# Two vectors of w_ada in shared tiles of 8 KB rows, half of them summed on TensorE, and tables and gate bias loaded later

## What was changed

Each of the first eight tiles now holds one row of 8 KB in each partition, with both vectors. VectorE takes the even tiles, both vectors in one instruction. For the odd tiles TensorE multiplies the tile by the column of silu(c), repeated over 128 columns (cols), and accumulates in four banks; acc is then added to the same banks through the matrix of ones. GpSimd issues the sixteen loads of the tables once the eighth tile of w_ada has landed, and the two loads of the gate bias after the rope keys have been copied.

```diff
--- before.py
+++ after.py
@@ -149,7 +149,7 @@
 def front_units():
 
 
-    units = [("ada", v, u, "dve") for v in (0, 1) for u in range(4)]
+    units = [("ada01", k, "pe" if k % 2 else "dve") for k in range(KD)]
     units += [("lat", u, "pe") for u in range(2)] + [("lat", 2, ("lat", 1, 1))]
     units += [(n, u, ("pe", (n, 3))[u]) for n in "qk" for u in range(2)]
     units += [("v", u, ("pe", ("v", 1))[u]) for u in range(2)]
@@ -276,6 +276,7 @@
         oT_lo = at("oT_lo", A_MQK + 8 * K, [P, 8, TT * P], F32R)
         gates = at("gates", A_GATE, [P, TT, 2 * D])
         tab = at("tab", A_TAB, [P, NA_H, 6, GRID])
+        cols = at("cols", A_TAB, [P, KD // 2, P])
         acc = at("acc", A_ADA, [P, 2, D])
         tab_back = at("tab_back", A_G3, [P, NA_H, 6, GRID])
         flip = at("flip", A_MQK + 4 * K, [P, P])
@@ -331,7 +332,7 @@
 
         full_f, out_act, out_dve = sem("front_full"), sem("front_act"), sem("front_dve")
         pe_used, ada_used, head_scored = sem("pe_used"), sem("ada_used"), sem("head_scored")
-        x_again = sem("x_again")
+        x_again, cols_made = sem("x_again"), sem("cols_made")
         acc_clear, turned_hi = sem("acc_clear"), sem("turned_hi")
         front_hi, front_lo, front_lo_pool = sem("front_hi"), sem("front_lo"), sem("front_lo_pool")
         csig, sc_made, ms, var, rstd = (sem(n) for n in ("csig", "sc_made", "ms", "var", "rstd"))
@@ -354,6 +355,8 @@
 
         def front_source(name):
             n = name[0]
+            if n == "ada01":
+                return w_ada[0].rearrange("(p k) n -> p k n", k=KD)[:, name[1]:name[1] + 1, 0:2 * D], 1, 2 * D
             if n == "ada":
                 _, v, u = name
                 s = w_ada[0].rearrange("(p k) n -> p k n", k=KD)[:, 2 * u:2 * u + 2, v * D:(v + 1) * D]
@@ -612,6 +615,7 @@
             pool.dma_start(nbc[:, 0:Q_LORA], q_norm_g.to_broadcast([P, Q_LORA])).then_inc(nbc_in, 16)
             pool.dma_start(nbc[:, Q_LORA:], kv_norm_g.to_broadcast([P, KV_LORA])).then_inc(nbc_in, 16)
             rpb = na_rpb[0]
+            arrived(pool, "ada01", KD - 1)
 
 
             for par in range(2):
@@ -619,8 +623,6 @@
                     src = bass.AP(rpb.tensor, rpb.offset + hd * RPB_R * RPB_C + (5 - par) * RPB_C + 16 - GRID,
                                   [[1, GRID], [RPB_C, 6], [1, GRID]])
                     pool.dma_start(tab_back[par * GRID:(par + 1) * GRID, hd], src).then_inc(rpb_in, 16)
-            for tt in range(TT):
-                pool.dma_start(gates[:, tt, :], b_gate.to_broadcast([P, 2 * D])).then_inc(bgate_in, 16)
             pool.wait_ge(con_in, 32)
             seq = [0]
 
@@ -651,6 +653,8 @@
                     drained(pool, "tab", NA_H * 6 * GRID // BANK - 1)
                 pool.tensor_copy(k96[:, tt, :, NOPE:QK], lat[:, tt, Q_LORA + KV_LORA:LAT].unsqueeze(1)
                                  .to_broadcast([P, M_H, ROPE])).then_inc(krope, 1)
+            for tt in range(TT):
+                pool.dma_start(gates[:, tt, :], b_gate.to_broadcast([P, 2 * D])).then_inc(bgate_in, 16)
             for tt in range(TT):
                 drained(pool, "uq", tt, 1)
                 rope(qm[:, tt, :].rearrange("p (h d) -> p h d", d=QK)[:, :, NOPE:QK], M_H, tt).then_inc(qrope, 1)
@@ -999,6 +1003,19 @@
 
             dve.wait_ge(csig, 1)
             link(dve.tensor_tensor(st[:, 16:24], st[:, 0:8], st[:, 8:16], ALU.mult))
+            odd = st[:, 16:24].rearrange("p (k two) -> p k two", two=2)[:, :, 1:2]
+            dve.tensor_copy(cols[:], odd.to_broadcast([P, KD // 2, P])).then_inc(cols_made, 1)
+
+            def first_ada_unit(k):
+
+
+                arrived(dve, "ada01", k)
+                if k == 0:
+                    for i in range(2):
+                        dve.wait_ge(ada_row[i], 16)
+                both = acc[:].rearrange("p v n -> p (v n)")
+                dve.scalar_tensor_tensor(both, unit_at("ada01", k), st[:, 16 + k:17 + k], both, ALU.mult, ALU.add).then_inc(ada_used, 1)
+                dve.wait_ge(ada_used, k // 2 + 1)
 
             def ada_unit(i, u):
 
@@ -1013,7 +1030,7 @@
                     if q == 0:
                         link(ins)
                 ins.then_inc(ada_used, 1)
-                dve.wait_ge(ada_used, 4 * i + u + 1)
+                dve.wait_ge(ada_used, 4 * (i - 1) + u + 1)
 
             def inverse(g, n):
 
@@ -1034,10 +1051,8 @@
                         dve.tensor_tensor(dst, b[:], gain, ALU.mult).then_inc(out_dve, 1)
 
             inverse(0, 2)
-            for u in range(4):
-                ada_unit(0, u)
-            for u in range(4):
-                ada_unit(1, u)
+            for k in range(0, KD, 2):
+                first_ada_unit(k)
             dve.wait_ge(gain_pre_in, 16)
             mod_drain(1)
             dve.wait_ge(rstd, 1)
@@ -1319,7 +1334,7 @@
             def mod(v):
 
                 i = (0, 1, *ADA_LATE).index(v)
-                pe.wait_ge(ada_used, 4 * i + 4)
+                pe.wait_ge(ada_used, 4 * i)
                 for half in range(2):
                     b = open_bank(pe, "mod", v, half)
                     pe.matmul(b[:], ones, acc[:, i % 2, half * BANK:(half + 1) * BANK], start=True, stop=True).then_inc(full_f, 1)
@@ -1333,8 +1348,21 @@
                             ins = pe.transpose(b[:, cc * P:(cc + 1) * P], src[:, tt, (4 * q + cc) * P:(4 * q + cc + 1) * P], ident)
                         ins.then_inc(full_f, 1)
 
-            mod(0)
-            mod(1)
+            def first_mods():
+
+
+                banks = [open_bank(pe, "mod", v, half) for v in range(2) for half in range(2)]
+                pe.wait_ge(cols_made, 1)
+                for k in range(1, KD, 2):
+                    arrived(pe, "ada01", k)
+                    for q, b in enumerate(banks):
+                        ins = pe.matmul(b[:], cols[:, k // 2], unit_at("ada01", k)[:, q * BANK:(q + 1) * BANK], start=(k == 1), stop=False, skip_group_check=True)
+                    ins.then_inc(pe_used, 1)
+                pe.wait_ge(ada_used, 4)
+                for q, b in enumerate(banks):
+                    pe.matmul(b[:], ones, acc[:, q // 2, (q % 2) * BANK:(q % 2 + 1) * BANK], start=False, stop=True, skip_group_check=True).then_inc(full_f, 1)
+
+            first_mods()
             turn_tile("hT", h, h_made, 1)
             for tt in range(TT):
                 for q in range(2):
```

## The program it belongs to

```python
sc = silu(c)                                   # c: (1, 1024)
mod = sc @ w_ada + b_ada                       # w_ada: (1024, 6*1024)
shift_a, scale_a, gate_a, shift_f, scale_f, gate_f = split(mod, 6)
h = rms_norm(x, g_attn_pre) * (1 + scale_a) + shift_a      # x: (256, 1024)
proj = h @ w_in    # neighbourhood q, k, v; MLA latents (q 384, kv 256, rope key 32); gate logits
o_na = neighborhood_attention(q, k, v, na_rpb)             # relative position bias
o_mla = mla_attention(...)
gates = sigmoid(gate_logits + b_gate)
x = x + gate_a * rms_norm((gates_na * (o_na @ w_na_up) + gates_mla * (o_mla @ w_mla_up)) @ w_out)
h = rms_norm(x, g_ffn_pre) * (1 + scale_f) + shift_f
x = x + gate_f * rms_norm(moe_ffn(h))          # top 4 of 32 experts, 384 MB of weights
```

## The kernel as it stood

| | us |
|---|---|
| median of 3 runs | 1442.07 (1441.37 to 1444.43) |
| profiled execution, its time | 1441.92 |
| profiled execution, its span | 1440.0 |
| PE busy in the span | 1272.0 (88%) |
| DVE busy | 446.4 (31%) |
| ACT busy | 306.8 (21%) |
| POOL busy | 211.9 (15%) |
| moved in the span | 470.13 MB, mean 326 GB/s |

### Its profile

One profiled execution on the slowest core, in us unless ns is written; L12 is line 12 of the kernel. 1 busy time (PEld: TensorE's weight loads), 2 busy tenths in 40 slices (PEclk: granted clock), 3 DMA queues, 4 the chain that ended last, 5 costly groups with the idle time before them and its releaser, 6 DMA issues.

```text
span 1440.0 us, 16968 instructions
## 1 busy us (share of the span) xinstructions
PE 1272.0 (88%) x5940; PEld 605.7 (42%) x5941; DVE 446.4 (31%) x486; ACT 306.8 (21%) x407; POOL 211.9 (15%) x334
## 2 busy tenths in 40 slices
PE   0499877786879999999999999999998989999995
PEld 0287665565523434343434343343432334343431
DVE  2653677764313212122121212322222122102123
ACT  1232323343213111111212111211221112011112
POOL 4022232310301010202011111102102101010100
PEclk9699788898589999999999999999999999999998
DMA  9735465545389999999899999999999999997992
GB/s 270 311 121 193 144 202 192 213 161 218 121 342 422 420 360 369 391 363 420 310 389 352 347 352 401 424 421 422 422 422 421 422 422 422 422 356 264 361 396 75
DMA packets 77284, 470.13 MB, mean 326 GB/s; under 512 B 7968, under 2 KB 8112, under 8 KB 27584
## 3 DMA queue, kind: packets, MB, share of 16 engines
q1 hardware_dynamic: 74432, 460.10, 81.5%
q0 software_dynamic: 2816, 9.55, 2.1%
HBM read 466.99 MB, written 2.62 MB: 326 GB/s over the span
## 4 chain that ended last, share of the span: by engine, by line
PE 82%; DMA 6%; DVE 6%; issue 3%; ACT 3%; SPq 0%; DVEq 0%; ACTq 0%
PE bank L1601 35%; PE bank L1615 17%; PE bank L1359 10%; PE bank L1575 6%; PE bank L1659 5%; DMA t_ring<-in_w 3%; DMA t_ring<-in_w_ada 3%; PE bank L1588 1%; PE bank L1630 1%; DVE a_acc L1012 1%; PE bank L1479 1%; DVE t_nmx L1123 1%; PE bank L1643 1%; PE bank L1455 1%; ACT t_ring_lo L423 1%
## 5 line engine op out<-in xcount | busy, mean ns | idle before, releaser
L1601 PE MATMUL bank<-t_ring,a_tok 128*64 128x512 f32 x1216 | 268.9, 595 | 2.0 <-DMA t_ring<-in_w 1.9
L1601 PE MATMUL bank<-a_more_ring,a_tok 128*64 128x512 f32 x1152 | 268.0, 612 | 0.0
L1615 PE MATMUL bank<-t_ring,a_uT 128*64 128x512 f32 x1152 | 254.6, 594 | 5.2 <-DMA t_ring<-in_w 4.4
L1274 DVE TENSOR_SCALAR a_glu<-bank 128x512 f32<-128x512 f32 x64 | 41.8, 689 | 458.7 <-PE bank L1601 458.7
L1601 PEld LDWEIGHTS bank<-t_ring,a_tok 128*64 128x64 f32 x1216 | 87.0, 138 | 178.5 <-issue 178.5
L957 ACT ACTIVATE a_lin<-bank 128x512 f32<-128x512 f32 x64 | 38.2, 597 | 550.0 <-PE bank L1601 544.5
L1615 PEld LDWEIGHTS bank<-t_ring,a_uT 128*64 128x64 f32 x1152 | 81.2, 137 | 164.7 <-issue 163.8
L1601 PEld LDWEIGHTS bank<-a_more_ring,a_tok 128*64 128x64 f32 x1152 | 78.9, 140 | 149.6 <-issue 149.4
L1257 DVE COPY a_ys<-bank 64x1024 f32<-64x1024 f32 x32 | 39.3, 1227 | 185.7 <-PE bank L1615 185.7
L1359 PE MATMUL bank<-t_ring_lo,a_hT 128*128 128x512 f32 (+1 forms) x288 | 91.4, 398 | 3.5 <-DVE a_mT_lo L1061 1.7
L1262 DVE TENSOR_TENSOR a_out_acc<-bank,a_out_acc 128x1024 f32<-128x1024 f32 x32 | 37.7, 1219 | 171.1 <-PE bank L1663 171.1
(11 more groups left out here) (218 smaller groups left out, 1239.7 us busy)
## 6 DMA issues: line engine op xcount, KB each, us to landing
t_ring<-in_w SPq DMA_DIRECT2D x256, 1024.0 KB, 11.0
a_more_ring<-in_w SPq DMA_DIRECT2D x128, 1024.0 KB, 9.1
t_ring<-in_w_ada SPq DMA_DIRECT2D x24, 1024.0 KB, 5.3
t_ring<-in_w_in SPq DMA_DIRECT2D x14, 1024.0 KB, 5.3
t_ring<-in_w_out SPq DMA_DIRECT2D x4, 1024.0 KB, 5.0
a_gates<-in_b_gate POOLq DMA_DIRECT2D x2, 1024.0 KB, 26.2
t_ring<-in_w_na_up SPq DMA_DIRECT2D x2, 1024.0 KB, 4.8
t_ring<-in_w_mla_up SPq DMA_DIRECT2D x2, 1024.0 KB, 4.9
```

What stands on the lines that cost most here:

```text
L1274: dve.tensor_scalar(glu[:, g].rearrange("p (j k q) -> p j k q", j=2, k=2), pairs[:, 0, g], LIMIT, None, ALU.min).then_inc(glu_made, 1)
L1601: ins = pe.matmul(ps[2 * g + c // 2][h * HALF:(h + 1) * HALF], tok[:, g, k, x], w[:, c * BANK:(c + 1) * BANK], start=False, stop=(k == KD ...
L1615: ins = pe.matmul(ps[4 + g][rows * HALF:(rows + 1) * HALF], uT[:, g, 2 * (blk // 2) + k, blk % 2], w[:, k, part * BANK:(part + 1) * BANK], ...
```

## Expected

The prediction took the wait for w_ada to bound the kernel until 53.6 us. Sums at 39.7 instead of 57.4 us save 17.7 us, less 1.5 us given back: 16 us, so 1426 us, range 1420 to 1434.

## Timing with the edit

New time over old: 0.9879, so faster.

| | before | after |
|---|---|---|
| median of 4 runs, us | 1443.16 (1441.37 to 1444.43) | 1425.64 (1424.57 to 1426.16) |
| ratio after to before | | 0.9879, 95% interval 0.9861 to 0.9896 |
| profiled execution: time, span | 1441.92, 1440.0 | 1426.16, 1424.4 |
| PE busy | 1272.0 (88%) | 1290.6 (91%) |
| DVE busy | 446.4 (31%) | 436.5 (31%) |

The account below looks back on a forecast made before the run.

Parts of the forecast that it names:

- Seven tiles at 2.6 us behind the first, last tile at 32 us: w_ada stream: first tile at 12.7 us, seven more at 410 GB/s end at 31 us, plus 1 us for gains.
- VectorE's pass on the seventh tile hides behind the arrival of the eighth: End of the w_ada stream: VectorE's 2.6 us pass on tile 6 adds no time, as tile 7 is still arriving.
- 3.8 us for TensorE's tile and 3.8 us for the four matmuls over acc: After the last w_ada tile: TensorE's two steps of four 512-column matmuls, 3.8 us each, put the sums at 39.7 us.
- The 8 KB rows alone bring little: w_ada loads: longer rows were to gain little, as 410 GB/s was reached without them; no size given.
- 1.5 us given back as the latent tiles come late: After w_ada: sixteen table loads starting at 32 us slow the three latent tiles, costing 1.5 us of the 17.7 us.
- The shift is carried to the end: Rest of the kernel: everything hangs on PE and its producers, so the earlier sums shorten the whole kernel.
- The tables are in time at 67 us: After the 18 us of latent products: tables are needed only near 67 us and should have landed by then.
- the way to a slower kernel (1446 us): Start: moved loads delay latent tiles about 18 us, TensorE's 3.8 us tile pass adds to it; chance of slower 0.03.

## Looking back

### Why the prediction was right

The main cause of the gain: the table loads (1.5 MB in rows of 256 B) and the gate bias (2 MB) no longer share the DMA engines with w_ada, so its eighth tile lands at 33.3 us instead of about 50.6 us. With those loads moved and nothing else, the kernel took 1427.65 us against 1442.58 us before, 14.9 us less; the whole change took off 17.5 us. Put back in front of w_ada one at a time in the changed kernel, the tables cost 14.3 us (1439.92 against 1425.64 us) and the gate bias 5.5 us (1431.17 us); the two do not add up, as with both in front it took 1440.32 us.

The prediction was 1426 us, 1420 to 1434; measured were 1425.64 us. Its steps:

- **Seven tiles at 2.6 us behind the first, last tile at 32 us.** Measured 33.3 us, near by two misses that went opposite ways. The first tile was in use at 11.0 us, not at 12.7 us. The seven behind it took 22.3 us; at 410 GB/s they take 17.9 us, which leaves 4.4 us for the gains still loading, where the sum had 1 us. From 10 to 20 us the queue of w_ada moved 2.43 MB and GpSimd's queue 1.12 MB of gains, in turns; from 26 to 34 us the queue of w_ada, then alone, moved 3.35 MB, 419 GB/s. The rate itself was rightly taken, though not where the prediction says: in the kernel before, gate bias was still loading until about 45 us (1.06 MB between 40 and 50 us), and only from 45 us on was w_ada's queue alone, also at 410 GB/s.
- **VectorE's pass on the seventh tile hides behind the arrival of the eighth.** Held: it ran from 30.9 to 33.3 us. Even with all eight tiles on VectorE it still kept up with the stream, at 2.35 us for each, and the kernel took 1426.35 us, the same within its interval. TensorE's share of the tiles is not what made the gain.
- **3.8 us for TensorE's tile and 3.8 us for the four matmuls over acc.** Measured 3.70 and 3.45 us, but not for the reason given. The row it was read from in the kernel before, x4 and 3.80 us, is one vector's product over acc: two matmuls of 512 columns, each recorded as two instructions. Four matmuls are x8, which at that speed would take about twice as long, some 7 us for each of the two steps. They took half of it as TensorE had been working on earlier tiles and ran at double speed. A count that was half and a speed that was half cancelled out; this step failed. That it was luck is shown by the other runs: with TensorE idle until the end the same eight instructions over acc took 6.43 us, and with gaps of 4.5 us or more ahead of its tiles its pass took 5.51 us. (The forecast's own terms, 32 + 3.8 + 3.8, make 39.6 us, not 39.7 us; measured were 40.5 us.)
- **The 8 KB rows alone bring little.** In the changed kernel they do: the last tile landed at 33.3 us with them and at about 34.1 us with rows of 4 KB. But the reason given, that 410 GB/s was reached without them, misses what they do in company. With the tables in front, they brought the last tile from about 50.6 to 46.0 us, and, with TensorE's half, the kernel to 1440.32 us, 2.3 us better than before.
- **1.5 us given back as the latent tiles come late.** Not so: they were there, and ScalarE waited for TensorE. The sum was near all the same. The lead of 16.9 us at the start of the latent products (66.96 to 50.06 us) shrank to 15.6 us in the span of the profiled executions. 0.6 us of that lies in the latent products, 18.62 against 17.99 us, and the trace shows it as TensorE's speed: 0.43 us from one recorded matmul of 512 columns to the next for the first 4.4 us (3.0 us before), then 0.23 us. 0.4 us more go in the attention and 0.2 us behind it, and no run isolates them. So the give-back was a mechanism that the sum did not have, and that its 1.5 us came near is luck. By the medians the gain was 17.5 us, with an interval from 15 to 20 us, which holds the forecast's 16 us as well.
- **The shift is carried to the end.** Held: what follows is paced by TensorE and by what feeds it, and 15.8 us of the lead are left at 303 us.
- **The tables are in time at 67 us.** Held: their products start at 68.69 us directly behind the latent products. The slump of the transfers, 237 GB/s at 40 to 50 us, falls where nothing waits for it. That answers the way to a slower kernel (1446 us), in which the moved loads would hold up the latent tiles by 18 us: ScalarE's copies of the first two latent tiles ran without a pause and were over at 42.9 us, ahead of hT.

### What to carry to other kernels

Look at the rate of the DMA engines, not only at their busy share: full engines at 250 GB/s in one stretch and at 410 GB/s in another were here the sign of a load in rows of 256 B, and what is wanted first should not have such a load beside it. If two queues must run together, give the urgent one the larger rows: the turns went by packets, and w_ada's last tile gained 4.6 us (by the estimate of 50.6 us) from rows of 8 KB instead of 4 KB. A count in a row is one of instructions: check how many matmuls it stands for, and what the engine did before, ahead of taking its time over.

### What the runs showed of the hardware

- **Turns by packets.** Whenever both queues had work for a whole window, their packet counts agreed within 3%: 337 and 337, 474 and 471, 232 and 231, 230 and 233. The bytes did not: 1.31 against 0.69 MB with rows of 4 KB, 1.68 against 0.47 MB with rows of 8 KB. So a load's cost to its neighbour does not go by its bytes: 1.5 MB of tables held up w_ada for 12.4 us, and 2 MB of gate bias in rows of 8 KB for 5.7 us. By bytes alone, at 410 GB/s, these would be 3.8 and 5.1 us (an estimate). The total rate shows the same: at 20 to 30 us the engines were full in both runs and moved 408 GB/s with the gate bias beside w_ada, and 254 GB/s with the tables. That it is the row length of the tables that does this, and not another property of these loads, is the likely reading, but no run varied it alone.
- **TensorE's speed and the granted clock.** A matmul of 512 float32 columns took about 1.9 us (3.78 us for two) when TensorE had been idle ahead of it, and about 0.9 us (3.45 us for four) behind other work. These fit the two levels, 1.2 and 2.4 GHz, one twice the other. The record of the granted clock shows it in some places: 0.50 at 53 to 58 us of the kernel before, with the slow product over acc. In others it does not. With all tiles on VectorE it reads 1.00 in both windows that hold the slow product over acc (PE, PEld, DVE, ACT, POOL, PEclk, DMA share, GB/s):

```profile
32.00:37.00 5.00, 1.80 (x2) 0.84 (x3) 2.92 (x2) 0.00 (x0) 4.11 (x7) 1.00 1.03 414
37.00:42.00 5.00, 4.62 (x7) 1.68 (x5) 1.04 (x2) 3.61 (x4) 5.00 (x9) 1.00 1.06 246
```

and in the changed kernel it also reads 1.00 for the fast one (37 to 42 us):

```profile
37.00:42.00 5.00, 3.47 (x9) 1.21 (x7) 2.08 (x3) 3.81 (x4) 5.00 (x9) 1.00 1.06 263
```

So in these windows the durations tell more than the granted clock does. The Trainium skill, "TensorE: Matmul & The Clock Gate", section "Part 1: The HAM clock gate", states that the default state is the slow one and that activity releases it, and warns that the recorded clock events have been seen to be unreliable on trn2. The durations agree with the first (1.9 us behind idle time, 0.9 us behind work), and the slow product at a recorded 1.00 with the second.
